# Copying 50 cache blocks one per weight piece from the first piece on, instead of three per two pieces over a middle range

**Profiler page.** How to read it: one execution, slowest core, us unless ns; L and a number is a source line. 1 busy time by engine, 2 the same in 40 slices (tenths; PEclk the granted TensorE clock), 3 DMA queues, 4 the chain that set the end, 5 groups by cost and what they waited for, 6 DMA issues and landing times.

```text
span 1148.7 us, 28815 instructions
## 1 busy us (share of the span) xinstructions
PE 1099.7 (96%) x12103; PEld 945.6 (82%) x12103; DVE 553.9 (48%) x1221; ACT 359.0 (31%) x655; POOL 179.3 (16%) x245
## 2 busy tenths in 40 slices
PE   4899999999999999999889999999999999999995
PEld 3799989999999998888658999999966677777651
DVE  1745566565655655344244434444575333323337
ACT  5423333333333333232134444443241211111122
POOL 0233334233331200000000000000002111111114
PEclk9999999999999999999998999999999999999998
DMA  9969999989967666645988788729777999999985
GB/s 353 319 208 347 365 337 357 346 303 346 383 234 276 229 218 208 227 172 184 336 296 309 273 303 279 273 76 294 300 300 266 397 421 423 423 423 424 424 339 203
DMA packets 164622, 350.19 MB, mean 305 GB/s; under 512 B 11595, under 2 KB 116219, under 8 KB 149998
## 3 DMA queue, kind: packets, MB, share of 16 engines
q1 hardware_dynamic: 151902, 325.06, 76.8%
q0 software_dynamic: 5808, 16.05, 4.0%
q10 hardware_dynamic: 6832, 7.93, 2.0%
HBM read 321.95 MB, written 115.14 MB: 381 GB/s over the span
## 4 chain that ended last, share of the span: by engine, by line
PE 85%; DMA 6%; DVE 4%; issue 2%; ACT 2%; SPq 0%; POOL 0%; DVEq 0%; ACTq 0%; POOLq 0%
PE psum L941 49%; PE psum L1289 12%; PE psum L1301 6%; PE psum L1016 3%; DMA e<-in_w_dram 2%; PE psum L1002 2%; PE psum L991 2%; PE psum L982 2%; PE psum L885 2%; PE psum L1038 2%; DMA kvr<-in_cache_v_dram 1%; PE psum L1065 1%; DMA y_rows<-yq 1%; PE psum L962 1%; DMA sttok<-in_state_conv_dram 1%
## 5 line engine op out<-in xcount | busy, mean ns | idle before, releaser
L941 PE MATMUL psum<-hHi,whi 128*128 128x272 f32 x1216 | 359.5, 296 | 3.0 <-DVE hLo L1733 2.2
L941 PE MATMUL psum<-hLo,whi 128*128 128x272 f32 x1216 | 352.0, 289 | 0.0
L941 PE MATMUL psum<-hHi,wlo 128*128 128x272 f32 x1216 | 350.6, 288 | 0.0
L941 PEld LDWEIGHTS psum<-hHi,whi 128*128 128x128 f32 x1216 | 229.9, 189 | 15.6 <-issue 9.9
L941 PEld LDWEIGHTS psum<-hHi,wlo 128*128 128x128 f32 x1216 | 229.9, 189 | 0.0
L941 PEld LDWEIGHTS psum<-hLo,whi 128*128 128x128 f32 x1216 | 229.3, 189 | 0.0
L1685 DVE TENSOR_TENSOR wlo<-wraw,whi 128x1024 fp32r<-128x1024 f32 x100 | 133.5, 1338 | 75.4 <-ACT whi L1432 74.8
L1289 PE MATMUL psum<-e,xs 128*32 128x256 f32 x3072 | 169.1, 379 | 0.0
L1289 PEld LDWEIGHTS psum<-e,xs 128*32 128x32 f32 x3072 | 116.7, 110 | 48.7 <-issue 0.8
L1432 ACT ACTIVATE whi<-wraw 128x1024 fp32r<-128x1024 f32 x100 | 104.8, 1052 | 24.8 <-PE psum L941 24.8
L2477 POOL DMA_INDIRECT xg<-x_tok,piece x45 | 42.7, 949 | 436.5 <-DVE piece L2185 250.3
(11 more groups left out here) (372 smaller groups left out, 1562.7 us busy)
## 6 DMA issues: line engine op xcount, KB each, us to landing
e<-in_w_dram SPq DMA_DIRECT2D x96, 1024.0 KB, 16.4
wraw<-in_w_in_dram SPq DMA_DIRECT2D x76, 512.0 KB, 6.2
out_dram<-in_cache_k_dram SPq DMA_DIRECT2D x32, 1022.0 KB, 9.4
out_dram<-in_cache_v_dram SPq DMA_DIRECT2D x32, 1022.0 KB, 7.9
adar<-in_w_ada_dram SPq DMA_DIRECT2D x36, 512.0 KB, 7.3
kvr<-in_cache_k_dram SPq DMA_DIRECT2D x8, 2048.0 KB, 8.0
kvr<-in_cache_v_dram SPq DMA_DIRECT2D x8, 2048.0 KB, 8.3
out_dram<-in_cache_k_dram SPq DMA_DIRECT2D x8, 1016.0 KB, 9.0
```

What stands on the lines that cost most here:

```text
L941: mm = pe.matmul(psum[:, t, 0:HALF], w[:, slot, k, :], x[:, k, cols], start=(k == 0 and n == 0), stop=(k == k_n - 1 and n == 2))
```

**Old kernel.**

- time, median of 3 runs: 1149.47 us (1147.15 to 1150.50)
- time of the profiled execution: 1150.50 us
- its span in the profile: 1148.7 us
- TensorE (PE) busy with matmuls: 1099.7 us, 96% of the span
- VectorE (DVE) busy: 553.9 us, 48%
- ScalarE (ACT) busy: 359.0 us, 31%
- moved by DMA: 350.19 MB, mean 305 GB/s
- chain that ended last: TensorE: 85%
- chain that ended last: DMA: 6%

**Task.**

```python
def decoder_layer(x, c, pos, conv_past, attn_fn, ...):
    h = rmsnorm(x, norm1_g) * (1 + sc1) + sh1            # sh1, sc1, ... = silu(c) @ w_ada + b_ada
    u_in, gate_c, gate_b, q, k, v, g_conv, g_attn = split_projection(h @ w_in)
    conv_y, conv_state = short_conv(gate_c * u_in, conv_w, conv_past)
    y_conv = (gate_b * conv_y) @ w_conv_out
    attn_o, kv_state = attn_fn(rope(q), rope(k), v)      # three windows: 128, 512 and 2048 rows
    y_attn = attn_o @ w_attn_out
    x = x + gt1 * ((sigmoid(g_conv) * y_conv + sigmoid(g_attn) * y_attn) @ w_o)
    h2 = rmsnorm(x, norm2_g) * (1 + sc2) + sh2
    return x + gt2 * hier_moe(h2, ...), kv_state + [conv_state]

def sample_attention(caches, q, k, v):
    for g in range(N_DIL):
        kc = jnp.concatenate([caches[2 * g], k[:, :, g]], axis=1)
        vc = jnp.concatenate([caches[2 * g + 1], v[:, :, g]], axis=1)
        L = caches[2 * g].shape[1]
        new_kv += [kc[:, -L:], vc[:, -L:]]               # the moved windows
```

**Change tried.** The number of copies issued at piece m no longer follows a rate of 50 copies over pieces 13 to 45. Instead each of the pieces 4 to 53 issues exactly one, at the same place in the loop body: after the piece's weight load and the modulation weights, before the zeros. The copies, their order and all waits are the same.

```diff
-    def shifts_until(m):
-        first, last = RING + 9, DEC_G0 // 2 - 1
-        return SHIFTS_AB * min(max(m - first + 1, 0), last - first + 1) // (last - first + 1)
-
     ZERO_N = len(ZERO_AT)
     ZEROED = 16 * (ZERO_N + 1)
@@
-                for dst, src in SHIFTS[shifts_until(m - 1):shifts_until(m)]:
+                if m < SHIFTS_AB + RING:
+                    dst, src = SHIFTS[m - RING]
                     sp.dma_start(dst, src).then_inc(shift_out, 16)
```

**Predicted.** The prediction took TensorE to set the pace where the change acts, with transfers hidden. At most 1 us returned in the middle against 0 to 1 us of early stall summed to about 0: 1149.5 us, range 1145.5 to 1154.5 us.

**Effect.** Change in run time: +0.56%.

| | before | after |
|---|---|---|
| median of 6 runs | 1147.93 us | 1155.47 us |
| lowest and highest | 1143.98 to 1150.50 us | 1153.41 to 1157.84 us |
| ratio, 95% interval | | 1.0056 (1.0038 to 1.0075) |
| profiled execution | 1150.50 us, span 1148.7 us | 1154.47 us, span 1152.6 us |

The kernel became 0.56% slower, about 6.4 us, with an interval of 4.4 to 8.6 us. The median of the six runs lies 1 us above the upper end of the predicted range, 1154.5 us. In all, 23 executions of the changed kernel are on record; their median is 1154.47 us, just inside that end. The ratio is close to that of this median to the median before, 1.0057; the two medians in the table would give 1.0066. The two profiled executions differ by less, 3.9 us of span: the one of before was its slowest, the one of after lies at the median of the 23.

What follows compares the result with a forecast made beforehand.

Steps and rivals of the forecast that it cites:

- 0 to 1 us of stall: Pieces 5 and 6, early copies: weights land later, slack of a few us before their splits; 0 to 1 us lost.
- Weights of pieces: Early loads: weights of pieces 5, 6 and 7 land about 3, 6 and 9 us later.
- The way to the other side: Pieces 5 and 6: late weights block ScalarE's split, evictions come late, TensorE stalls 6 us, 1155.5 us; slower had chance 0.22.
- The middle: From 86 to 316 us: transfers are hidden, so thinner copies return at most the 1.26 us in which TensorE was idle.
- The late end: Pieces 46 to 53, eight copies: there is room, with DMA engines 66% busy from 316 to 412 us.

**Why the prediction of no change missed the loss.**

- **The main cause.** Nine of the 50 copies moved to pieces 4 to 12. There they fill the sync engine's queue ahead of a load that TensorE needs soon: a block of modulation weights (`adar`), the second that the loop over the pieces brings, in four quarters of 512 KB. Its last quarter landed at 97.57 us instead of 88.8 us, while TensorE wanted it at about 94.6 us. TensorE waited 3.08 us, then ran its next matmuls at a lower granted clock (0.76 over 7 us, before 1.00), and the stretch grew by 4.76 us in the profiled execution. With all 50 copies left at their new places and only the four quarters of each block issued together, the wait was gone and the ratio to the kernel before was 1.0010 (0.9995 to 1.0026); the change itself had 1.0056 (1.0038 to 1.0075). The nine early copies alone, the other 41 in their old range, gave the loss back: 1.0061 (1.0040 to 1.0081).
- **The step that failed: "0 to 1 us of stall" at the early end.** The prediction saw that the early queue is tight and that each copy there costs 3 us of queue. It then followed only the weights of the pieces, which TensorE uses three pieces after their split, and left out the other loads in the same queue. The modulation weights had 6.5 us between landing (88.8 us) and use (95.3 us). Eight copies stand ahead of the last quarter; at 3 us each they are 24 us, of which the idle share of the DMA engines before the change (29% of the 30 us from 60 to 90) could absorb 8.7. The rest, about 15 us by this estimate, is more than the slack; the quarter landed 8.8 us later. The rate rose from 226 to 374 GB/s in those 30 us, which makes room for 4.4 MB of the copies' 8.4 MB, more than the idle share tells; so the estimate is too high. The profile before held the slack and the idle share.
- **Weights of pieces: right for TensorE, with one reading wrong.** The weights of pieces 5, 6 and 7 were said to land about 3, 6 and 9 us later without stopping TensorE for more than 1 us. They landed 2.1, 5.4 and 8.9 us later. TensorE waited for none of these loads, and 0.35 us for keys that VectorE computed behind the late split of piece 5. But that split did not have the few us of slack that the prediction read: before the change the weights of piece 5 landed at 57.2 us and their split began at 57.27 us.
- **The way to the other side: right time, wrong road.** The strongest way to a slower end was priced at 1155.5 us, and the median of the six runs was 1155.47 us. But it went by work that queues up behind a blocked split, and stalls TensorE by 6 us; in the changed kernel this road cost TensorE 0.35 us. That the numbers agree is luck. Nor does it bear the forecast out that the time lies within 1 us of the end of its range, 1154.5 us: no term of its sum was a loss of this kind.
- **The middle: right.** Thinner copies were said to return at most 1.26 us. From 104.80 us on, the changed kernel took 318.38 us for 36 splits; the kernel before took 318.35 us from 100.70 us on. The DMA share from 86 to 316 us fell from 0.97 to 0.86 and bought nothing: before the change no wait of TensorE there was on a load.
- **The late end: no loss shown.** With no copy ahead of piece 13 and all 50 spread over pieces 13 to 53 the ratio was 1.0016 (0.9997 to 1.0034), and TensorE's wait on the samples' caches was 7.4 us, against 7.3 before.
- **It is the bytes ahead in the queue.** With three early copies, at pieces 10 to 12, the last quarter landed at 87.4 us and nothing was lost (1.0001, 0.9984 to 1.0018). With eighteen, two at each of the pieces 4 to 12, TensorE waited 22.8 us for the same block and the kernel took 2.79% more. The last quarter took 6.1 us from issue to landing before, 10.71 us with nine copies early, and 14.28 us with eighteen. The Trainium skill, in "DMA: Bandwidth & Descriptors" under "Queues, rings and completion order", says that each DMA engine takes descriptors in the order of their ring. By that rule a load issued behind a copy comes behind it on each engine, and the trace agrees: in the changed kernel the copy issued at 85.67 us landed at 94.6 us, and the quarter issued behind it, at 86.85 us, landed at 97.57 us.
- **What stays open.** The profiled stalls are 4.76 us (the change) and 2.49 us (early copies alone, by the same two evictions), and the timed losses 6.4 and 7.0 us. The first lies within its interval (4.4 to 8.6 us), the second profile shows less than its interval (4.6 to 9.3 us). From the split of piece 11 to that of piece 47 all seven profiles took the same time, 318.34 to 318.38 us, so the rest is not there. In the profile of the early copies alone 2.1 us more went by in the sixteen splits that follow that of piece 59 (127.29 us, before 125.18; the five others 123.99 to 125.53). Whether the early copies have a part in this, and whether the stall is longer in the executions that were not profiled, was not seen.

**What to carry to other kernels.**

Before moving transfers within a queue, list every load behind their new place, not the most frequent one alone, and for each compare the time between its landing and its use with the bytes that come to stand ahead of it. The load whose slack runs out first decides, and it may be a rare one: here one block of modulation weights with 6.5 us of slack, among weights of pieces 5 to 10 that came 2.1 to 14.5 us late and held TensorE up for 0.35 us. When such a load becomes late, issue it earlier: here that took the loss away (ratio 1.0010, 0.9995 to 1.0026) with every copy left where it was.

**What was not expected of the hardware.**

- A full queue delays the issuing as well. One copy of 1 MB held the sync engine for 7.65 us after the change (from 48 to 56 us the DMA share was 1.04), where the copies issued between 337 and 372 us before it took 0.59 to 0.89 us each (from 316 to 412 us the DMA share was 0.66). So the last quarter was not only slower to land (10.71 us for 6.1), but left 4.15 us later (86.85 for 82.70).
- A short wait can cost more than itself. Behind 3.08 us of idle TensorE the next 64 matmuls took 3.22 us in place of 1.88 us, with the granted clock at 0.76 over the 7 us from 98 us; behind a wait of 2.42 us, with the early copies alone, they took 1.96 us and the clock stayed at 1.00 over the same window. With eighteen early copies a wait of 2.81 us, at 60.6 us, was followed by a granted clock of 0.51 from 63.4 to 66 us. Three waits don't make a rule.
